# Two activation buffers stored as joined halves, and two sums of squares per head taken through TensorE in two rounded passes

## What was changed

`ya` and `u` get second layouts in which the high and the low part of a block of 256 tokens lie side by side (512 elements), with 536 elements (2144 bytes) from one block to the next; the stages that read 256 tokens use them. `ya` loses its old layout, and its region gets 512 bytes smaller. A rounded copy of the ones, `ones_r`, is made once. For the keys of the delta-rule branch and the queries of fox, ScalarE squares twice, once with rounded output (`sq_hi`) and once in full; a new VectorE step takes the difference (`sq_lo`), and TensorE adds up both with `ones_r` in two rounded passes. The places of a few steps in the plans move by one or two blocks. The diff leaves out the places where `u_seq` becomes `ux_seq` in the stages of the second block, and the record of offsets in `Temps`.

```diff
--- before.py
+++ after.py
@@ -172,6 +172,7 @@
 CONST, CONST_AT = constants()
 EARLY = CONST_AT["future"][0]
 X_PARTS = 4
+BLOCK = 2 * SEQ + 24
 OUT_PARTS = 8
 
 
@@ -206,9 +207,15 @@
         u_at = region(KT * 2 * TOK * 4)
         u = place("u", [P, KT, 2, TOK], F32R, u_at)
         h_gained = place("h_gained", [P, KT, SEQ], F32, u_at)
-        ya_at = region(2 * KT * TOK * 4)
-        ya_rows = place("ya", [P, KT, 2, TOK], F32R, ya_at)
-        ya_x = ya_rows[:, :, :, META:]
+        ya_at = region(KT * BLOCK * 4)
+
+        def joined(name, where):
+
+            both = place(name, [P, KT, BLOCK], F32R, where)[:, :, 0:2 * SEQ]
+            return both.rearrange("p k (a n) -> p k a n", a=2)
+
+        ya_x = joined("ya", ya_at)
+        ux = joined("ux", u_at)
         yb_at = region(2 * KT * SEQ * 4)
         yb_x = place("yb", [P, KT, 2, SEQ], F32R, yb_at)
         h = place("h", [P, KT, SEQ], F32, yb_at)
@@ -341,6 +349,9 @@
 
         def u_seq(k):
             return u[:, k, :, META:]
+
+        def ux_seq(k):
+            return ux[:, k]
 
         def u_q(k):
             return u[:, k, :, Q_FROM:]
@@ -454,13 +465,13 @@
         def high_part(act, norm, k):
 
             await_tile(act, NORM_AFTER[norm], k)
-            act.activation(u[:, k, 0, META:], h[:, k], ACT.Copy, scale=gain(norm, k)).then_inc(sem("u hi"), 1)
+            act.activation(ux[:, k, 0], h[:, k], ACT.Copy, scale=gain(norm, k)).then_inc(sem("u hi"), 1)
 
         def low_part(dve, norm, k):
 
             dve.wait_ge(sem("u hi"), norm * KT + k + 1)
-            dve.scalar_tensor_tensor(out=u[:, k, 1, META:], in0=h[:, k], scalar=gain(norm, k),
-                                     in1=u[:, k, 0, META:].bitcast(F32), op0=ALU.mult,
+            dve.scalar_tensor_tensor(out=ux[:, k, 1], in0=h[:, k], scalar=gain(norm, k),
+                                     in1=ux[:, k, 0].bitcast(F32), op0=ALU.mult,
                                      op1=ALU.subtract).then_inc(sem("u lo"), 1)
 
         def sum_squares(gp, norm):
@@ -554,6 +565,17 @@
         FW = (META + P, TOK)
         F_AT = (0, META + P)
 
+        ones_r = mt("ones_r", [P, P], F32R)
+        sq_lo = place("sq_lo", [P, TOK], F32R, mt.at["sq"])
+        sq_hi = {"gdn k": place("sq_hi_k", [P, TOK], F32R, mt.at["qk"])}
+        for x in ("fox q", "fox k"):
+            sq_hi[x] = place("sq_hi_" + x.replace(" ", "_"), [P, TOK], F32R, mt.at["th"])
+        SPLIT = ("gdn k", "fox q",)
+
+        def squares_of_head(name, n):
+
+            return n * (len(SPLIT) + 1) - len(SPLIT) + (SPLIT + ("gdn o",)).index(name)
+
         MB = 2 * MIX_TILES
         def norm_of_head(name, n):
 
@@ -563,7 +585,7 @@
 
 
         PE_PLAN = (
-            (28, "columns"), (80, "k sum"), (84, "turn"), (87, "qk"), (88, "kk"), (96, "fq sum"), (97, "transpose"),
+            (28, "columns"), (81, "k sum"), (84, "turn"), (87, "qk"), (88, "kk"), (98, "fq sum"), (98, "transpose"),
             (101, "prod", 1), (104, "fk sum"), (107, "step", 1), (110, "turn inverse", 1), (110, "prod", 2), (112, "step", 2),
             (115, "turn inverse", 2), (115, "prod", 3), (116, "logits"), (116, "turn v"), (117, "step", 3), (124, "turn inverse", 3), (124, "prod", 4), (124, "turn p"),
             (124, "step", 4), (128, "turn inverse", 4), (128, "prod", 5), (128, "fox out"), (131, "step", 5), (135, "turn inverse", 5), (135, "prod", 6),
@@ -572,13 +594,13 @@
         ACT_PLAN = (
             (29, "columns"), (56, "tanh", "v"), (64, "tanh", "q"), (65, "tanh", "k"), (65, "tanh", "z"),
             (69, "k square"), (72, "k root"), (79, "cols"), (81, "decay"), (83, "turned"), (90, "fq square"),
-            (96, "fq root"), (99, "fk square"), (105, "fk root"), (116, "soft"), (120, "f v"), (126, "q square"),
+            (97, "fq root"), (99, "fk square"), (105, "fk root"), (116, "soft"), (120, "f v"), (126, "q square"),
             (127, "f pt"), (127, "f out"), (141, "v new m"), (142, "state"), (149, "v new", 0), (169, "v new", 1),
             (176, "o square"), (180, "o root"), (185, "y hi"))
         DVE_PLAN = (
             (36, "conv", "v"), (49, "conv", "q"), (51, "silu", "v"), (60, "conv", "k"), (62, "silu", "q"),
-            (68, "silu", "k"), (71, "unit k"), (72, "g diff"), (72, "fox bias"), (76, "silu", "z"), (84, "decay b"),
-            (86, "b mat"), (92, "qk"), (96, "level", 0), (98, "mask", 1), (99, "q dec"), (103, "unit fq"),
+            (68, "silu", "k"), (70, "k rest"), (71, "unit k"), (72, "g diff"), (72, "fox bias"), (76, "silu", "z"), (84, "decay b"),
+            (86, "b mat"), (90, "fq rest"), (92, "qk"), (96, "level", 0), (98, "mask", 1), (99, "q dec"), (103, "unit fq"),
             (105, "unit fk"), (108, "level", 1), (112, "inverse turned", 1), (112, "mask", 2), (112, "level", 2), (114, "inverse turned", 2), (114, "mask", 3),
             (114, "logits"), (119, "level", 3), (120, "soft"), (120, "inverse turned", 3), (120, "mask", 4), (127, "level", 4), (127, "meta", 0),
             (127, "inverse turned", 4), (127, "mask", 5), (127, "meta", 1), (127, "f out"), (128, "level", 5), (128, "meta", 2), (129, "inverse turned", 5), (129, "final"),
@@ -805,6 +827,12 @@
                 pe.wait_ge(sem("length sq"), at_)
                 if at_ > 1:
                     pe.wait_ge(sem("length ln"), at_ - 1)
+                if name in SPLIT:
+                    pe.wait_ge(sem("cleared"), 19)
+                    pe.matmul(bank[2][:, :width], ones_r[:], sq_hi[name][:, :width], start=True, stop=False)
+                    pe.matmul(bank[2][:, :width], ones_r[:], sq_lo[:, :width], start=False,
+                              stop=True).then_inc(sem("length sum"), 1)
+                    return
                 pe.matmul(bank[2][:, :width], const("ones"), sq[:, :width], start=True,
                           stop=True).then_inc(sem("length sum"), 1)
 
@@ -1052,7 +1080,7 @@
 
             matrix("out", mx, ("mix lo", KT, 1))
             for q in range(QUARTERS):
-                matrix(f"up{q}", u_seq, ("u lo", KT, 1), None if q else lambda: total(pe, 0))
+                matrix(f"up{q}", ux_seq, ("u lo", KT, 1), None if q else lambda: total(pe, 0))
                 matrix(f"down{q}", ya, ("hidden lo", (q + 1) * KT, 1))
             def c_sums(g):
 
@@ -1297,6 +1325,10 @@
 
             def square(name, n, src, width, pre):
 
+                if name in SPLIT:
+                    act.activation(sq_hi[name][:, :width], src, ACT.Square, scale=pre)
+                    act.activation(sq[:, :width], src, ACT.Square, scale=pre).then_inc(sem("squared"), 1)
+                    return
                 act.activation(sq[:, :width], src, ACT.Square, scale=pre).then_inc(sem("length sq"), 1)
 
             def root(name, n, width, scale, last_unit, eps="eps"):
@@ -1332,6 +1364,7 @@
                 act.wait_ge(sem("silu"), n * 4 - 1)
                 if n > 1:
                     act.wait_ge(sem("length rs"), norm_of_head("gdn o", n - 1))
+                    act.wait_ge(sem("gdn o"), 2 * (n - 1))
                 square("gdn k", n, kT[:], TOK, 0.5)
 
             def act_q_square(n):
@@ -1343,6 +1376,7 @@
                 b, turn = head_tile("fq", n)
                 act.wait_ge(tile_free[b], turn + 2)
                 act.wait_ge(sem("length rs"), norm_of_head("gdn k", n))
+                act.wait_ge(sem("silu"), 4 * n)
                 square("fox q", n, fq[:], SEQ, 1.0)
 
             def act_fk_square(n):
@@ -1354,7 +1388,7 @@
             def act_o_square(n):
                 act.wait_ge(sem("gdn o"), 2 * n)
                 act.wait_ge(sem("length rs"), norm_of_head("fox k", n))
-                act.activation(sq[:, :SEQ], bank[6][:, 0:SEQ], ACT.Square).then_inc(sem("o squared"), 1)
+                act.activation(sq[:, :SEQ], bank[6][:, 0:SEQ], ACT.Square).then_inc(sem("squared"), 1)
 
             def act_cols(n):
                 act.wait_ge(sem("col"), n)
@@ -1779,6 +1813,7 @@
                 dve.memset(conv_in[x][:, 0:3], 0.0).then_inc(sem("cleared"), 1)
             for x in (k_dec_m, v_new_m, f_pt_m, f_v_m):
                 dve.memset(x[:], 0.0).then_inc(sem("cleared"), 1)
+            dve.tensor_copy(ones_r[:], const("ones")).then_inc(sem("cleared"), 1)
             dve.wait_ge(sem("sc act"), 4)
             dve.scalar_tensor_tensor(out=sc_t[0][:], in0=sc_xs[:], scalar=0.0, in1=sc_t[2][:], op0=ALU.max,
                                      op1=ALU.add).then_inc(sem("sc dve"), 1)
@@ -2004,8 +2039,14 @@
                                          in1=bank[3][:, P:2 * P], op0=ALU.mult,
                                          op1=ALU.add).then_inc(sem("state"), 1)
 
+            def dve_rest(name, n, width):
+
+                dve.wait_ge(sem("squared"), squares_of_head(name, n))
+                dve.tensor_tensor(sq_lo[:, :width], sq[:, :width], sq_hi[name][:, :width].bitcast(F32),
+                                  ALU.subtract).then_inc(sem("length sq"), 1)
+
             def dve_o_add(n):
```

(17 more changed lines are left out.)

## What the kernel has to compute

```python
def l2_normalize(x):
    return x * lax.rsqrt(jnp.sum(jnp.square(x), axis=-1, keepdims=True) + NORM_EPS)
...
def gated_deltanet_branch(qkv, z, b, a, conv_w, a_log, dt_bias, norm_g):
    ...
    q = l2_normalize(q.reshape(B, Lp, GDN_HEADS, GDN_DK))
    k = l2_normalize(k.reshape(B, Lp, GDN_HEADS, GDN_DK))
    ...
def fox_branch(qkv, f_logit, q_norm_g, k_norm_g, f_bias):
    ...
    q = heads(rms_norm(q.reshape(B, L, FOX_HEADS, FOX_DH), q_norm_g))
    k = heads(rms_norm(k.reshape(B, L, FOX_HEADS, FOX_DH), k_norm_g))
...
def hybrid_layer(h, ...):
    u = rms_norm(h, mix_norm_g)
    p = u @ w_in
    ...
    mix = jax.nn.sigmoid(gate_a) * (y_a @ w_o_gdn) + jax.nn.sigmoid(gate_b) * (y_b @ w_o_fox)
    h = h + mix @ w_out
    u = rms_norm(h, mlp_norm_g)
    h = h + jnp.square(jax.nn.relu(u @ w_up)) @ w_down
    return h
```

## Baseline

| | us |
|---|---|
| median of 3 runs | 2772.41 |
| lowest and highest run | 2772.25, 2773.69 |
| the profiled execution | 2774.34 |
| its span | 2772.5 |
| TensorE (PE) busy in the span | 2740.4 (99%) |
| TensorE weight loads (PEld) | 2466.9 (89%) |
| VectorE (DVE) | 2018.1 (73%) |
| ScalarE (ACT) | 1409.7 (51%) |
| GpSimd (POOL) | 290.1 (10%) |

### Profiler output for the unedited kernel

One profiled execution on the slowest core, in us unless ns is written; L12 is line 12 of the kernel. 1 busy time (PEld: TensorE's weight loads), 2 busy tenths in 40 slices (PEclk: granted clock), 3 DMA queues, 4 the chain that ended last, 5 costly groups with the idle time before them and its releaser, 6 DMA issues.

```text
span 2772.5 us, 50822 instructions
## 1 busy us (share of the span) xinstructions
PE 2740.4 (99%) x17645; PEld 2466.9 (89%) x17645; DVE 2018.1 (73%) x3665; ACT 1409.7 (51%) x2437; POOL 290.1 (10%) x259
## 2 busy tenths in 40 slices
PE   7999999999999999999999999999999999999998
PEld 7999999999999888888888888888888998888887
DVE  7887888788788666667765666756777777788875
ACT  6556655655665434444443444534545555445553
POOL 0000000000000000004700000000460001500024
PEclk9999999999999999999999999999999999999999
DMA  6444444444454555566565555665555554554445
GB/s 216 150 156 138 155 142 155 138 148 154 142 155 135 178 190 188 183 191 217 177 196 189 181 192 182 190 192 182 192 177 175 164 168 159 183 166 144 144 156 181
DMA packets 130235, 472.74 MB, mean 171 GB/s; under 512 B 15136, under 2 KB 15136, under 8 KB 129952
## 3 DMA queue, kind: packets, MB, share of 16 engines
q1 hardware_dynamic: 126144, 457.37, 51.3%
q0 software_dynamic: 3936, 13.34, 1.6%
HBM read 468.40 MB, written 2.25 MB: 170 GB/s over the span
## 4 chain that ended last, share of the span: by engine, by line
PE 95%; DVE 2%; ACT 1%; issue 1%; DMA 0%; DVEq 0%; SPq 0%; ACTq 0%
PE bank L310 42%; PE bank L311 21%; PE bank L312 7%; PE bank L313 7%; PE bank L314 7%; PE bank L808 1%; PE bank L854 1%; PE bank L863 1%; DVE w_lo L286 1%; PE bank L1078 1%; PE bank L1238 0%; PE bank L920 0%; PE bank L1155 0%; PE bank L1254 0%; PE bank L874 0%
## 5 line engine op out<-in xcount | busy, mean ns | idle before, releaser
L286 DVE TENSOR_TENSOR w_lo<-raw,w_hi 128x1024 fp32r<-128x1024 f32 x862 | 1058.7, 1253 | 133.5 <-ACT w_hi L280 129.2
L280 ACT ACTIVATE w_hi<-raw 128x1024 fp32r<-128x1024 f32 x862 | 896.9, 1053 | 438.6 <-PE bank L311 426.4
L310 PE MATMUL bank<-u,w_hi 128*128 128x512 f32 x2768 | 995.9, 401 | 0.0
L311 PE MATMUL bank<-u,w_lo 128*128 128x256 f32 x2768 | 779.0, 281 | 0.0
L310 PE MATMUL bank<-ya,w_hi 128*128 128x512 f32 x1792 | 629.7, 395 | 0.7 <-DVE h L2199 0.7
L310 PEld LDWEIGHTS bank<-u,w_hi 128*128 128x128 f32 x2768 | 520.5, 188 | 115.5 <-issue 2.8
L311 PEld LDWEIGHTS bank<-u,w_lo 128*128 128x128 f32 x2768 | 523.0, 189 | 0.9
L311 PE MATMUL bank<-ya,w_lo 128*128 128x256 f32 x1792 | 504.9, 282 | 0.0
L312 PE MATMUL bank<-u,w_hi 128*128 128x272 f32 (+2 forms) x1552 | 483.5, 312 | 4.9 <-DVE u L434 2.9
L313 PE MATMUL bank<-u,w_hi 128*128 128x272 f32 (+2 forms) x1552 | 445.3, 287 | 0.0
L314 PE MATMUL bank<-u,w_lo 128*128 128x272 f32 (+2 forms) x1552 | 445.1, 287 | 0.0
(11 more groups left out here) (401 smaller groups left out, 3140.3 us busy)
## 6 DMA issues: line engine op xcount, KB each, us to landing
raw<-in_stream SPq DMA_DIRECT2D x864, 512.0 KB, 3.7
mix_row<-rows POOLq DMA_DIRECT2D x16, 408.0 KB, 4.7
xT<-in_xT SPq DMA_DIRECT2D x4, 544.0 KB, 5.9
mix_coef_m<-meta_rows POOLq DMA_DIRECT2D x16, 128.0 KB, 4.5
h<-in_xT POOLq DMA_DIRECT2D x1, 2048.0 KB, 9.4
out_dram<-h SPq DMA_DIRECT2D x8, 256.0 KB, 2.4
consts<-in_consts POOLq DMA_DIRECT2D x1, 1817.0 KB, 8.2
meta_rows<-mix_b_mat POOLq DMA_DIRECT2D x16, 1.0 KB, 3.0
```

What stands on the lines that cost most here:

```text
L280: act.activation(w_hi[:, slot], raw[:, slot], ACT.Copy).then_inc(hi_ready, 1)
L286: dve.tensor_tensor(w_lo[:, slot], raw[:, slot], w_hi[:, slot].bitcast(F32), ALU.subtract).then_inc(lo_ready, 1)
L310: pe.matmul(o, a, x, start=first, stop=False)
L311: return pe.matmul(o[:, 0:SEQ], b, x[:, 0], start=False, stop=last)
```

## Measured

The edit cost 0.67% of the run time.

The changed kernel takes 2791.3 us (median; 2790.43 to 2792.08), the one before beside it 2772.33 us. The ratio is 1.0067, with a 95% interval of 1.0054 to 1.0080: slower by 19 us.

A forecast was written before the change was run, and what follows sets the result against it. TensorE was taken to bound the kernel wherever the change acts (busy 856.31 of 860 us in the mix stage). 2772.4 - 6.4 for the sums, zero for layout and added ScalarE and VectorE work, gave 2766 us, between 2752 and 2774.

The forecast's parts named there:

- both can hold beside TensorE; I take nothing for them: Mix stage: ScalarE's second square and VectorE's subtraction, twice per head, estimated 13 us each, fit beside TensorE; cost zero.
- The sums' passes: Mix stage, TensorE: two rounded passes replacing one full-precision sum save 0.205 and 0.195 us, 16 times each: 6.4 us.
- The layout: zero: About 4560 products reading u and ya: closing the gap gains zero, with some chance of a few nanoseconds either way.
- The strongest way to the other side: Products reading joined blocks run at out's 353 ns rather than 348, 23 us over 4560 products: 2789 us.
- The smaller rival: Mix stage: VectorE, waiting for ScalarE's second square, delivers w_lo half a microsecond late per head, 8 us: 2774 us.

## Afterwards

### Why the prediction was wrong

The prediction was 2766 us, between 2752 and 2774, and faster; the kernel took 2791.3 us and is slower by 19. The main cause is VectorE's subtraction in the chain from ScalarE's square to TensorE's sum. With that subtraction left out (the second pass then read the high part again), and both squares, both rounded passes and the layout kept, the kernel took 2768.2 us: the subtraction costs 23.1 us, though it is only 0.43 us of work 32 times, 14 us, on an engine that has 170 us to spare in this stage.

**The step that failed: "both can hold beside TensorE; I take nothing for them".** This was said of ScalarE's second square and VectorE's subtraction, twice per head. It read the spare time of VectorE (690 of 860 us busy) and ScalarE (505) as if work could be put anywhere. But the sums stand in TensorE's order a few blocks behind the squares, and the products behind a sum do not overtake it. The Trainium skill says the same in "TensorE: Matmul & The Clock Gate", section "Step-by-step: what each phase is for": only weight loads are pulled ahead, and the "MATMULs themselves stay in program order". The trace agrees: PE waited 27.2 us before 31 of 32 sums while the products behind each sum were of the same slab as those ahead of it, with its weights split. What it waited for was never VectorE's capacity. For the fox queries it was VectorE's order: the squares were ready 0.4 us before PE came, and then the subtraction stood behind the rest of the head's matrix and a slab of 1.22 us, 1.63 us per head. For the keys it was the length of the chain: VectorE had stood idle for 3.67 us, the squares ended 0.09 us before PE came, and the 0.44 us of the subtraction itself became 0.43 us of wait per head. Another 0.37 us per head came before the turn of the key (its transposition on TensorE), which is there without the subtraction too. With the fox queries' subtraction moved ahead of the slab, all work unchanged, the kernel took 2780.6 us, 10.7 less (the wait before the sum fell by 18 us in all, and one behind it, at the first step of the head's inverse, grew by 6); the rival that the added work costs wherever it stands would have left 2791.

**The sums' passes: 6.4 us of saving.** The size agrees with the changed kernel's 6.6 us by the starts on TensorE, but by luck, as two errors cancel. The sum that was read (0.455 us) was that of the fox keys, which is not changed; the two that are changed cost more before, 0.56 us for the keys and 0.54 for the fox queries. A fox query sum before:

```profile
443.74 0.70 PE L808 MATMUL bank<-mix_sq,consts 128*128 128x256 f32 x2
444.08 0.48 PE L312 MATMUL bank<-u,w_hi 128*128 128x272 f32 x1
444.40 0.29 PE L313 MATMUL bank<-u,w_hi 128*128 128x272 f32 x1
```

From its start to L313 are 0.66 us, of which L312 has 0.12, so 0.54. The two rounded passes after a wait cost 0.36 us rather than 0.25, since the first then takes 0.23 instead of 0.12; without a wait the passes save 9.6 us in all. But that saving did not reach the end of the kernel: with the subtraction and ScalarE's second square both left out, and the high part passed twice, the kernel took 2766.6 us, as much as with the new layout alone (2766.5). It came back as waits of TensorE at the turn of the key and at the first step of the head's inverse (5.9 and 5.6 us), both of which hang on VectorE. TensorE had waited there in the kernel before already, 0.36 and 0.41 us from the last product where 0.12 is usual. So its 856 of 860 us of busy time did not mean that what is taken from it comes off the time. As long as no subtraction stands in between, the step of the inverse starts 4.82 us after VectorE took the fox query tile, with the full-precision sum or with the rounded passes, and the fox sum lies within this time. The turn hangs on the key sum, which the change sets one block (0.37 us) later; that this shift is what took the keys' saving was not tried apart.

**The layout: zero.** Wrong by 6 us in the good direction: with the new layout alone the kernel took 2766.5 us against 2772.7. The rows showed a gap at 2176 bytes (348 and 349 ns per product) and no gap at 2048 (353), and the prediction took the first to be free and the second for the cost of joining. They differ in two things. Joined at 2144 bytes, `ya` took 346 ns; joined at 2048, 351, in a profiled execution of 2783.7 us, while most runs of that kernel took near 2771.

**The strongest way to the other side, 2789 us,** is close to the measured time by accident. It rested on joined blocks running at 353 ns; they run at 346, and the loss lies in the mix stage, which doesn't read them. That mechanism shows only with 2048 bytes between blocks. Nor would it have come to 23 us: of the 4560 products that it counts, 1024 still read `u` in its old layout, and 5 ns on the other 3536 are 18 us. The smaller rival (VectorE waits for the second square and `w_lo` comes late, 8 us) named the right engine and the wrong victim: no wait for `w_lo` was added (1.6 us, once, before and after); the sum was late, and for the fox queries because of `w_lo`.

### What to carry to other kernels

A step that is handed to one more engine gets its own length and that engine's order as a latency: find the instruction that it will stand behind, and the distance to the one that needs it, before calling its time hidden. An engine with 20% of its time free can still be 1.6 us late. And when the bounding engine is at 99%, ask which small chains have less slack than what is to be removed, since the saving goes there first. Look for them in the distances between starts: here two waits of 0.24 and 0.29 us per head were missing from the list of waits, most of each being hidden behind the recorded time of the matmul before. When places in a static plan are moved, look at those that hang on them as well (argued from the turn of the key, not tried).

### What the hardware showed that was not expected

- The distance between blocks changes the rate at which TensorE reads its moving operand: 512 columns took 230.5 ns from start to start with 2144 bytes and the halves joined, 232.7 with 2176 bytes and a gap, 236.1 with 2048 bytes and the halves joined (in an execution of that kernel's slower cluster), all at a granted clock of 1.00. The Trainium skill, "TensorE: Matmul & The Clock Gate", section "Step-by-step: what each phase is for", states a gap of about 216 ns for 512 columns; here no layout came to it, and the measured numbers decide. What in the addresses does it, the runs do not tell. `yb`, joined at 2048 bytes in every kernel and untouched by the change, took 236 ns in all eight profiles. But for `mx`, also joined at 2048 bytes and at the same addresses in all kernels with the new layout of `ya`, the stream took between 230 and 236 ns (230 with the layout alone, 236 without the subtraction), so more than the addresses plays a part.
- The first rounded pass of a sum takes 0.23 us to the next start after TensorE has waited, against 0.12 without a wait, so each of these waits cost 0.1 us beyond itself. With both squares and no subtraction the key sums' first pass took 0.20 us though no wait showed before it; why is open.
- With 2048 bytes between blocks the same kernel ran in two clusters, near 2771 and near 2784 us; with 2144 bytes ten runs stayed within 1.7 us.
